# The last four chunks of the second feed-forward matrix in two token parts of 256

**Profiler page.** How to read it: one execution, slowest core, us unless ns; L and a number is a source line. 1 busy time by engine, 2 the same in 40 slices (tenths; PEclk the granted TensorE clock), 3 DMA queues, 4 the chain that set the end, 5 groups by cost and what they waited for, 6 DMA issues and landing times.

```text
span 1816.1 us, 24359 instructions
## 1 busy us (share of the span) xinstructions
PE 1798.2 (99%) x9011; PEld 1454.2 (80%) x9011; DVE 1144.7 (63%) x1729; ACT 835.3 (46%) x1405; POOL 37.0 (2%) x60
## 2 busy tenths in 40 slices
PE   9999999999999999999999999999999999999998
PEld 7887777777788888888887888788888878887786
DVE  6724565676666666533546563778787876656667
ACT  7315565554443435342434343656444455524452
POOL 0000000000101010100000000000000000000000
PEclk9999999999999999999999999999999999999999
DMA  5233131231421232124334444454465577777767
GB/s 198 93 121 112 53 111 53 89 115 53 145 105 70 88 111 93 71 101 173 133 130 154 144 141 150 163 185 145 132 227 204 192 254 248 254 256 250 255 217 253
DMA packets 112740, 274.28 MB, mean 151 GB/s; under 512 B 12368, under 2 KB 12400, under 8 KB 112624
## 3 DMA queue, kind: packets, MB, share of 16 engines
q1 hardware_dynamic: 110320, 268.55, 43.2%
q10 hardware_dynamic: 2304, 4.20, 0.6%
HBM read 194.04 MB, written 78.66 MB: 150 GB/s over the span
## 4 chain that ended last, share of the span: by engine, by line
PE 89%; DVE 5%; DMA 4%; issue 1%; ACT 1%; SPq 0%; DVEq 0%; ACTq 0%
PE gemm L392 11%; PE gemm L394 11%; PE gemm L393 11%; PE gemm L818 3%; PE gemm L820 3%; PE gemm L819 3%; PE z L2026 2%; PE z L2029 2%; PE z L2030 2%; PE z L1782 2%; PE gemm L1983 2%; PE dn L1804 2%; PE gemm L1985 2%; PE gemm L1984 2%; DMA w_raw<-w_stream 2%; PE z L2057 1%
## 5 line engine op out<-in xcount | busy, mean ns | idle before, releaser
L392 PE MATMUL gemm<-act_hi,w_hi 128*128 128x512 f32 x832 | 348.6, 419 | 0.5 <-issue 0.5
L394 PE MATMUL gemm<-act_hi,w_lo 128*128 128x512 f32 x832 | 326.0, 392 | 0.0
L393 PE MATMUL gemm<-act_lo,w_hi 128*128 128x512 f32 x832 | 325.1, 391 | 0.0
L370 DVE TENSOR_TENSOR w_lo<-w_raw,w_hi 128x1024 fp32r<-128x1024 f32 x114 | 142.8, 1253 | 170.1 <-ACT w_hi L366 145.5
L394 PEld LDWEIGHTS gemm<-act_hi,w_lo 128*128 128x128 f32 x832 | 156.3, 188 | 34.9
L392 PEld LDWEIGHTS gemm<-act_hi,w_hi 128*128 128x128 f32 x832 | 157.2, 189 | 29.3 <-issue 4.8
L393 PEld LDWEIGHTS gemm<-act_lo,w_hi 128*128 128x128 f32 x832 | 157.5, 189 | 26.1 <-issue 1.4
L438 ACT ACTIVATE stage<-gemm,cols 128x512 f32<-128x512 f32 x104 | 71.6, 688 | 228.5 <-PE gemm L394 224.8
L366 ACT ACTIVATE w_hi<-w_raw 128x1024 fp32r<-128x1024 f32 x102 | 107.3, 1052 | 32.4 <-PE gemm L820 15.8
L2225 DVE TENSOR_TENSOR_SCAN a_P<-a_keep,a_P,a_floor 128x512 f32<-128x512 f32 (+3 forms) x96 | 94.0, 1008 | 37.6 <-ACT a_keep L1275 37.3
L818 PE MATMUL gemm<-act_hi,w_hi 128*128 128x512 f32 x256 | 101.0, 395 | 0.5 <-DVE w_lo L370 0.4
(11 more groups left out here) (500 smaller groups left out, 4043.5 us busy)
## 6 DMA issues: line engine op xcount, KB each, us to landing
w_raw<-w_stream SPq DMA_DIRECT2D x142, 512.0 KB, 4.1
projections<-stage SPq DMA_DIRECT2D x60, 512.0 KB, 2.9
w_raw<-w_stream SPq DMA_DIRECT2D x112, 256.0 KB, 4.3
hidden_quarters<-mixed SPq DMA_DIRECT2D x92, 256.0 KB, 4.0
sum_x<-hidden_quarters SPq DMA_DIRECT2D x50, 256.0 KB, 3.9
gate<-projections SPq DMA_DIRECT2D x48, 256.0 KB, 2.7
f_t<-hidden_quarters SPq DMA_DIRECT2D x44, 256.0 KB, 4.4
d_in<-projections SPq DMA_DIRECT2D x12, 512.0 KB, 5.8
```

The source lines that it names most:

```text
L370: nc.vector.tensor_tensor(w_lo[s][:], w_raw[s][:].rearrange("p (k c) -> p k c", k=KT), w_hi[s][:].bitcast(f32), ALU.subtract).then_inc(lo_ ...
L392: nc.tensor.matmul(g_bank[hf][:], w_hi[s][:, k, :], a_hi[:, k, t], start=(k == 0), stop=False)
L393: nc.tensor.matmul(g_bank[hf][:], w_hi[s][:, k, :], a_lo[:, k, t], start=False, stop=False)
L394: last = nc.tensor.matmul(g_bank[hf][:], w_lo[s][:, k, :], a_hi[:, k, t], start=False, stop=(k == KT - 1))
```

**Starting point.**

| | us |
|---|---|
| median of 3 runs (1817.15 to 1818.6) | 1817.59 |
| the profiled execution | 1817.88 |
| its span in the profile | 1816.1 |
| TensorE products busy | 1798.2 (99%) |
| VectorE busy | 1144.7 (63%) |
| ScalarE busy | 835.3 (46%) |
| last chunk's last product starts | 1801.36 |
| VectorE's scaling of the second half starts | 1805.81 |

**Computes.**

```python
def rms_norm(x, g):
    xf = x.astype(jnp.float32)
    y = xf * lax.rsqrt(jnp.mean(xf * xf, axis=-1, keepdims=True) + NORM_EPS)
    return (y * g.astype(jnp.float32)).astype(x.dtype)
...
        h = rms_norm(x, norm_g[l, 2])
        f = jnp.square(jax.nn.relu(h @ w_ff1[l])) @ w_ff2[l]
        x = x + rms_norm(f, norm_g[l, 3])
```

**Modification.** The last four chunks are gone through twice: first with tokens 512 to 767 into the bank `o_bank`, then with tokens 768 to 1023 into `c_bank`. Evacuation, square, column sum, inverse root and scaling of the second half are each done in two parts of 256 tokens. The column sum of the first part stands after the second chunk of the second pass. The identity products, ScalarE's copies and the stores keep 512 tokens and wait for both parts.

```diff
-            square_out(15)
-            inverse_norm(act, 1, root_out, e_total, e_ln, e_root)
+            for part in range(2):
+                act.wait_ge(ev_d, EV0 + 16 + part)
...
+                nc.scalar.activation(n_sq[1][:, bank_part(part)], mixed[:, 6, end_part(part)], ACT.Square).then_inc(e_sq, 1)
+                act.wait_ge(e_total, 2 + part)
+                nc.scalar.activation(root_out[:, end_part(part)], d_bank[1 - part][:, bank_part(part)], ACT.Ln, scale=1.0 / D, bias=eps).then_inc(e_ln, 1)
+                act.wait_ge(e_ln, 2 + part)
+                nc.scalar.activation(root_out[:, end_part(part)], root_out[:, end_part(part)], ACT.Exp, scale=-0.5).then_inc(e_root, 1)
...
+            def chunk_products(c, bank, t):
...
+                for k in range(4):
+                    nc.tensor.matmul(o, weight_slot(c, 0)[:, k, :], cell(p, kq, 0)[:, k, t], start=(kq == 0 and k == 0 and p in (1, 2, 5, 3)),
...
+            def end_total(part):
+
+                o = d_bank[1 - part][:, bank_part(part)]
+                if part:
+                    pe.wait_ge(e_ln, 1)
+                nc.tensor.matmul(o, ones[:], sum_sq[:, end_part(part)], start=True, stop=False)
+                if part:
+                    bring_x1(0)
+                pe.wait_ge(e_sq, 16 + part)
+                nc.tensor.matmul(o, ones[:], n_sq[1][:, bank_part(part)], start=False, stop=True).then_inc(e_total, 1)
...
+                last = chunk_products(c, chunk_bank(p, np_), bank_part(0) if c >= N_CH - 4 else slice(0, HALF))
                 last.then_inc(st_mm, 1)
...
-            bring_x1(0)
-            pe.wait_ge(e_sq, 16)
-            nc.tensor.matmul(d_bank[1][:], ones[:], n_sq[1][:], start=False, stop=True).then_inc(e_total, 1)
+            pe.wait_ge(ev_d, EV0 + 15)
+            for c in range(N_CH - 4, N_CH):
+                last = chunk_products(c, c_bank, bank_part(1))
+                if c == N_CH - 3:
+                    pe.wait_ge(e_added, 1 + 15)
+                    end_total(0)
+            last.then_inc(st_mm, 1)
+            end_total(1)
             for k in range(1, N_PE_END):
                 bring_x1(k)
             for k in range(N_PE_END):
-                pe.wait_ge(e_scaled, KT + k + 1)
+                pe.wait_ge(e_scaled, 2 * KT + k + 1)
                 nc.tensor.matmul(end_bank(k)[:], ident, mixed[:, k, half_of(1)], start=False, stop=True).then_inc(end_sum, 1)
...
-            take_chunk(N_CH - 1)
+            take_part(0)
             dve.wait_ge(e_root, 2)
+            for k in range(KT):
+                if k == 5:
+                    take_part(1)
+                scale_part(0, k)
+            for k in range(N_PE_END, KT):
+                add_part(0, k)
+            dve.wait_ge(e_root, 3)
             for k in range(KT + 1):
                 if k < KT:
-                    scale_end(1, k)
+                    scale_part(1, k)
                 if k > N_PE_END:
-                    add_end(1, k - 1)
+                    add_part(1, k - 1)
```

More of the change, by code:

```diff
@@ L805, in half_of, with end_part, bank_part @@
             return slice(HALF * hf, HALF * hf + HALF)
+        def end_part(part):
+            return slice(HALF + 256 * part, HALF + 256 * part + 256)
+        def bank_part(part):
+            return slice(256 * part, 256 * part + 256)
         def half_pass(n0):
@@ L1179, in _ @@
                     else:
-                        sp.wait_ge(out_ready, KT + k - N_PE_END + 1)
+                        sp.wait_ge(out_ready, KT + KT - N_PE_END + k - N_PE_END + 1)
                     sp.dma_start(outT[k, :, half_of(hf)], mixed[:, k, half_of(hf)]).then_inc(out_st, 16)
@@ L1685, in _ @@
                     inverse_norm(act, 0, root_out, e_total, e_ln, e_root)
-            square_out(15)
-            inverse_norm(act, 1, root_out, e_total, e_ln, e_root)
+            for part in range(2):
+                act.wait_ge(ev_d, EV0 + 16 + part)
+                if part == 0:
+                    act.wait_ge(e_added, 1 + 14)
+                nc.scalar.activation(n_sq[1][:, bank_part(part)], mixed[:, 6, end_part(part)], ACT.Square).then_inc(e_sq, 1)
[3 more added lines that the diff above has]
+                nc.scalar.activation(root_out[:, end_part(part)], root_out[:, end_part(part)], ACT.Exp, scale=-0.5).then_inc(e_root, 1)
             for k in range(N_PE_END):
@@ L2034, in _, with bring_x1 @@
                 seventh(m, p)
+            def chunk_products(c, bank, t):
+                p, np_, kq = CH[c]
+                o = bank[:, t]
+                for k in range(4):
+                    nc.tensor.matmul(o, weight_slot(c, 0)[:, k, :], cell(p, kq, 0)[:, k, t], start=(kq == 0 and k == 0 and p in (1, 2, 5, 3)),
+                                     stop=False, skip_group_check=True)
+                    nc.tensor.matmul(o, weight_slot(c, 0)[:, k, :], cell(p, kq, 1)[:, k, t], start=False, stop=False, skip_group_check=True)
+                    last = nc.tensor.matmul(o, weight_slot(c, 1)[:, k, :], cell(p, kq, 0)[:, k, t], start=False, stop=(kq == 3 and k == 3),
+                                            skip_group_check=True)
+                return last
+            def end_total(part):
[7 more added lines that the diff above has]
+                nc.tensor.matmul(o, ones[:], n_sq[1][:, bank_part(part)], start=False, stop=True).then_inc(e_total, 1)
+            def bring_x1(k):
+                pe.wait_ge(x1_back[4 + k // 2], 48)
+                if k == 0:
+                    pe.wait_ge(ev_a, EV0 + 12)
+                nc.tensor.matmul(end_bank(k)[:], ident, x_end[:, k, half_of(1)], start=True, stop=False)
             for c, (p, np_, kq) in enumerate(CH):
@@ L2767, in add_end, with take_part, scale_part, add_part @@
                 nc.vector.tensor_tensor(o, o, x_end[:, k, half_of(hf)], ALU.add).then_inc(out_ready, 1)
+            def take_part(part):
+                dve.wait_ge(st_mm, MM0 + 84 + N_CH + part)
+                o = mixed[:, 6, end_part(part)]
+                nc.vector.tensor_tensor(o, o, (c_bank if part else o_bank)[:, bank_part(part)], ALU.add).then_inc(ev_d, 1)
+            def scale_part(part, k):
+                o = mixed[:, k, end_part(part)]
+                nc.vector.scalar_tensor_tensor(o, o, cols[:, V_NORM + 24 + k:V_NORM + 25 + k], root_out[:, end_part(part)],
+                                               ALU.mult, ALU.mult).then_inc(e_scaled, 1)
+            def add_part(part, k):
+                dve.wait_ge(e_scaled, KT * (1 + part) + k + 1)
+                dve.wait_ge(x1_back[4 + k // 2], 48)
+                o = mixed[:, k, end_part(part)]
+                nc.vector.tensor_tensor(o, o, x_end[:, k, end_part(part)], ALU.add).then_inc(out_ready, 1)
             def add_square(i):
```

**After the run.** New time over old: 1.0019, so close to no change.

| | before | after |
|---|---|---|
| median of 18 runs each | 1817.95 us | 1821.12 us |
| ratio, 95% interval | | 1.0019 [1.0012, 1.0026] |
| the profiled execution | 1817.88 us | 1822.17 us |
| its span in the profile | 1816.1 us | 1820.4 us |
| TensorE products busy | 1798.2 us | 1800.5 us |

The kernel became slower by 0.19%, about 3.2 us.

What follows compares the result with a forecast made beforehand. TensorE bounds the last stage, then a serial tail. Products end near 1804.2 instead of 1801.8, row 3 is ready near 1812.6, five stores end near 1817, about 0.7 us later: 1818.3 us predicted, range 1815.8 to 1820.4.

Steps and rivals of the forecast that it cites:

- Direction and mechanism: End of the kernel: TensorE's products end later, VectorE about 2 us earlier, but stores wait for row 3; about 0.7 us later.
- The likeliest class, within 0.2%: Whole kernel: time stays within 0.2% of the kernel before; chance 0.88.
- The way to the other side: Last four chunks: pace 0.113 us and no stall let VectorE's gain of about 2 us reach the stores; 1816.0 us.
- Pace: TensorE, last four chunks: 96 products of 256 columns at 0.113 to 0.126 us each, 10.9 to 12.1 us in all.
- The fear that weight loads would not hide: TensorE's short products: weight loads 0.19 us long fail to hide; main reason for slower by over 0.2%, chance 0.08.
- TensorE's tail: TensorE after the products: residual products, second column sum and four identity products, about 7.8 us, from 1804.2 to 1812.0.
- Stall: TensorE at the third of the four chunks: lower weights from VectorE ready only at 1794.38, some 0.6 us of waiting.
- The end of the stores: After row 3, ready near 1812.6: five queued 256 KB stores at 0.64 us each, end near 1817.
- the forecast end of the products: TensorE, last four chunks: products end near 1804.2 us instead of 1801.8.

Runs made afterwards that it cites:

- another order of the passes: Changed kernel with chunks 108 and 109 done for both token parts before 110 and 111, first column sum after chunk 110's second pass: 1820.82 us, ratio 1.0014.
- the changed kernel's other trace: The changed kernel run again with no edit, beside the kernel before: 1820.65 us, ratio 1.0013.

**Why the prediction failed on size.**

**The measured cause.** The change lengthened the product stream of TensorE, the engine that bounds the kernel, by 3.25 us, and shortened the tail behind it by 0.94 us. So the end region, from the first of the four split chunks (chunk 108) to the end, became 2.31 us longer in the profiled executions. With the products split alone and the tail as it was, the end region was already 2.65 us longer than before and the kernel took 1820.1 us against 1817.67 beside it. The 3.25 us are 1.8 of stall for the weights of the third of the four chunks (chunk 110), 0.86 of the column sum of the first part (the first 256 tokens) inside the stream, and 0.6 of pace.

**Direction and mechanism: right.** The prediction said that the split would cost TensorE more than VectorE's earlier scaling returns, because rows 0 to 3 of the output come by way of TensorE and are stored first. That happened: VectorE's part of the tail became 4.28 us shorter, the tail 0.94. Issuing the stores as the rows became ready made the tail about 0.7 us shorter, in each of two kernels (12.89 and 12.85 us against 13.56). The likeliest class, within 0.2%, came true only barely: the ratio is 1.0019, with an interval up to 1.0026. The way to the other side that was named, a pace of 0.113 us and no stall, did not come: even without the wait for chunk 110 the end region was 26.72 us against 25.39 before.

**Pace: right.** It was put at 0.113 to 0.126 us for a product of 256 columns, from float32 products of 128 columns; measured 0.1196. The fear that weight loads would not hide did not come true. The Trainium skill, TensorE: Matmul & The Clock Gate, section LDWEIGHTS (loading the stationary operand), puts a load of 128 columns at 128/1.2, about 107 ns. An estimate from that section alone is a pace no shorter than 107 ns; the measured 119.6 ns is in accord with it, while the rows show a single load as 190 ns.

**TensorE's tail: right.** About 7.8 us were forecast from the last chunk's end to the last product with the identity, by which TensorE adds the residual; the chain after the change has 7.76 (1807.00 to 1814.76).

**Stall: the step that failed.** It was put at 0.6 us, from one instant of one trace, 3.67 us after chunk 108 began, for the lower weights of chunk 110. They came at 4.49 us, and TensorE waited 1.52 us (1.8 with the start behind it); in three other runs with the same order of products it waited 1.21, 1.50 and 0.34 us. Of the 1.2 us that the term lacked, 0.8 are the later weights; the other 0.4 are the pace (TensorE gets there sooner at 0.1196 us than at the upper end of the forecast pace) and 0.17 us for starting again.

The weights hang on a transfer: VectorE waited 0.46 us for it (0.38 before) and then needed 4.51 us (4.48 before) for seven operations in its fixed order, the last of which makes the lower weights. What moves is when the seven begin: 0.02 us before chunk 108 after the change, 0.81 us before it in the trace before. In all seven traces of split products the weights came 3.31 to 4.76 us after chunk 108, in six of them at 4.19 or later, so the one instant of 3.67 us was an early one; with one trace of the kernel before, it stays open whether the change itself makes them later.

The kernel before could hide such shifts, since it needed chunk 110 only 5.4 us after chunk 108; half-width passes need it after 2.9 us. Multiplying the first pass of the last two chunks with weights that lay ready took the end region from 27.70 and 27.38 to 26.72 us, and with the stores in order of readiness to 26.05, against 25.39 before. No run moved the lower weights of chunk 110 forward in VectorE's order, though their inputs lay ready 2.4 us before (1794.10 against 1796.51).

**A step that was not in it.** From the first part's inverse root (VectorE's first scaling) on, the kernel needs 15.2 to 15.3 us to the end, in four traces: two of the changed kernel, one with another order of the passes, one without the stall. VectorE comes to the first part's bank only after the first half's scalings and adds, 8.64 us after chunk 108 began in the trace after the change; so part of the stall was hidden, and without it TensorE waited 0.30 us for the first part's square instead.

**The end of the stores: a term too small.** From row 3 being ready to the end 4.4 us were forecast and 5.02 measured. Five stores at 0.64 us are 3.2 of them; 1.2 us were left for issue and landing, without a row, and 1.8 were needed.

**The sum.** The end region was forecast as about 26.3 us (1817 less 1790.71) and measured as 27.70 and 27.38. For 27.70, the stall was 1.2 us above its term and the end of the stores 0.6; the pace was 0.4 below the 1.0 us that the forecast end of the products leaves for it. (The forecast time adds 0.7 us to the kernel before, although 1817 lies 0.9 us behind 1816.1.) The medians differ by 3.2 and 3.0 us in two comparisons, the end regions by 2.31 and 1.99 us. So the end region alone would give about 1820.3 us, just inside the range; the further 0.9 to 1.0 us no run explains. They are within the intervals (0.0012 to 0.0026 and 0.0004 to 0.0022 of 1818 us), and whether the change also costs something before chunk 108 stays open. The range, too narrow at the top by 0.7 us, had no room for that.

That chunk 108 begins later in the traces of the changed kernel (1792.7 and 1793.4 us, 1790.7 before) is no sure sign of such a cost. It began anywhere from 1787.6 to 1793.4 us in the eight traces, though what stands before it is the same, and TensorE's granted clock goes with it. From 127 to 138 us, with TensorE busy throughout, the clock was 1.00 of full speed (2.4 GHz) in the trace that began earliest, 0.84 in six, and 0.69 in the trace after the change, so in part at the lower level of 1.2 GHz. From 1660 to 1675 us it was 0.89 in the trace after the change, and from 1690 to 1705 us 0.89 in the changed kernel's other trace, where all others show 1.00. An estimate from these figures (length times what is missing to 1.00) is 5.1 and 3.4 us lost in the two traces of the changed kernel, which began last, 1.8 in five (1789.6 to 1791.2), and none in the earliest (1787.6). In the end region, up to TensorE's last product, the clock was 1.00 in all eight.

**What to carry to other kernels.**

Splitting the last tile of work to overlap its tail pays only if the engine that bounds the kernel does no more for it; here TensorE paid a column sum, a slower pace and a stall, and more than half of the tail was TensorE's own (7.76 of 13.56 us). Going through four tiles at half width makes the weights due in half the time: count the slack of every producer from several executions, not from one instant of one trace, and look at what its queue does between its last input and the weights. Before expecting an engine's lead to reach the end, look at the order in which the stores are issued and at what stands ahead of the first overlapped step in that engine's own queue.

**What the runs showed of the hardware.**

- A pair of weight load and float32r product with 256 columns went every 0.1196 us, with 512 columns every 0.227 us: halving the width cost 5% per column, although a weight load shows as 0.19 us in the rows.
- VectorE's add went every 0.33 us on 256 columns (four in 1.34 us, the next row starting at 1809.98 after 1808.64) and every 0.60 us on 512 (two took 1.29 us, a single one 0.69). The Trainium skill, VectorE: DVE Perf Modes, section The TRN2 errata — SBUF-src ops pay a fixed extra latency per instruction, gives 58 cycles plus one per element at 0.96 GHz for such work, 327 and 594 ns; the trace agrees.
- The last stores of 256 KB ran at 405 to 410 GB/s while several were queued, and at 305 to 318 where they came one at a time, 0.86 us apart; 256 KB in 0.86 us are 305 GB/s, so the second figure is the pace at which rows became ready, not a slower transfer. The Trainium skill, DMA: Bandwidth & Descriptors, section Where 436 GB/s comes from, gives 435 GB/s as the ceiling of the ports; no slice of these traces is above it.
